# The second adaptive part is loaded and worked off ahead of the second chunk's rows, and products with high weight parts stand ahead of those with low weight parts

## The chip, the cores and the metric

The kernel runs on one core of a Trainium2 chip (trn2). The metric is the device time of one execution in microseconds. Lower is better. All times below are in microseconds from the start of the span unless another unit is named.

## What is computed

One step of a hybrid encoder layer. 1024 prompt rows and 8 x 16 sample rows of 1024 elements (1152 rows, nine tiles of 128) are layer-normalised, scaled and shifted by an adaptive modulation, and projected; then come windowed attention, a pooling mixer, gates and an output projection. Only the front is touched by the change:

```
mod = jax.nn.silu(c) @ w_ada + b_ada
shift, scale, gate = jnp.split(mod, 3, axis=-1)
h = (_layer_norm(x) * (1.0 + scale[:, None, :].astype(jnp.float32))
     + shift[:, None, :].astype(jnp.float32)).astype(x.dtype)
proj = h @ w_in
```

## The kernel before

The program is written out engine by engine; each engine runs its list in the order in which it stands, and semaphores are the only order between engines. A product in float32 quality is made of three products of shorter numbers: a weight block `w` is split in `w_hi` and `w_lo = w - w_hi`, the activation `h` in `h_hi` and `h_lo`, and `w_hi*h_hi`, `w_lo*h_hi` and `w_hi*h_lo` add up in one PSUM bank.

The 1152 rows are three chunks of 384 columns (chunk 0 is row tiles 0 to 2, chunk 1 tiles 3 to 5, chunk 2 tiles 6 to 8). The depth of 1024 is eight slices k of 128. The modulation comes in parts: part a gives shift and scale for slices 2a and 2a+1, and needs 2 MB of `w_ada`, loaded as two halves into `wada[a]`. So a pair of slices of a chunk can be multiplied when its rows have been loaded, normalised and transposed and its part of the modulation is there.

For each part: `ada(a)` on TensorE (L539) multiplies by the conditioning, `evac_ada(a)` on ScalarE (L875) moves the result out of PSUM, `select(a)` on TensorE (L548) turns it, and `modulation(a)` on VectorE (L1054) writes scale and shift. For each chunk: `x_stats(t)` on VectorE (L1027 to L1035, five instructions a tile), `inv_std(t)` on GpSimd (L1314, L1317), `normalise(t)` on ScalarE (L867), all for the three row tiles. For each slice of each chunk: `x_transpose` on TensorE (three transposes, L568), `h_full` on VectorE (L1078, writes `hx`), `h_high` on ScalarE (L888) and `h_low` on GpSimd (L1331). The order in which slices are transposed is the table `T_ORDER`; the other lists use the same numbering.

While rows still arrive, TensorE works on four units at once: the blocks K and V (weight blocks 0 and 1) for chunks 0 and 1. `high_pair(c, a)` makes the products of `h_hi` for both blocks and slices 2a and 2a+1 (L595 with `w_hi`, L596 with `w_lo`, in turn); `low_pair(c, a)` those of `h_lo` (L608). `w_lo` of block 0 is made on GpSimd (L1322), that of block 1 on VectorE (`w_low(1)`, L1043). `keep_busy(n)` (L624) multiplies n times on zeroes, into a bank that nobody reads. From unit 6 on (L645 to L647) the weight blocks follow each other with three products a slice.

SyncE issues all transfers on one queue, in this order: conditioning, row tiles 0 to 2, small tables, `w_ada` part 0, weight blocks 0 and 1, row tiles 3 to 5, `w_ada` parts 1 to 3, row tiles 6 to 8, then later weights.

Of the kernel before, what the change touches and what calls it, by code (L numbers as in the profile page):

```python
# [42 lines left out]
CW = TOK // NCH  # L43
# [92 lines left out]

T_ORDER = [("p", c, k) for a in range(4) for c in range(2) for k in (2 * a, 2 * a + 1)]
T_ORDER += [("s", 2, 0)] + [("p", 2, k) for k in range(4)] + [("s", 2, 1)] + [("p", 2, k) for k in range(4, KT)]  # L140

HI_ORDER = T_ORDER[:16] + [T_ORDER[m] for m in (17, 16, 18, 19, 20, 22, 21, 23, 24, 25)]
# [54 lines left out]
def hybrid_step(nc, x_all, cT_d, bT_d, w_ada, w_in, w_out, w_pool, pscale_d, sinkp_d, sinks_d, kcT, vc, kc_tail, vc_tail,  # L197
# [170 lines left out]
    with block as block:  # L368
# [3 lines left out]
        def _(sp):  # L372
            sp.dma_start(cT[:], cT_d).then_inc(ld_c, 16)

            def load_ada(a):
                for h in range(2):
                    k = slice(KT // 2 * h, KT // 2 * (h + 1))
                    sp.dma_start(wada[a][:, k, :], w_ada[a][:, k, :]).then_inc(ld_ada[a][h], 16)

            def load_x(t):  # L380
                sp.dma_start(xs[:, t, :], x_all[t]).then_inc(ld_x[t], 16)

            def load_w(b):
                if b >= RAW:
                    sp.wait_ge(whi_done, b - RAW + 1)
                    w_low_done(sp, b - RAW)
                sp.dma_start(w_raw[:, b % RAW], w_in[b]).then_inc(ld_w[b % RAW], 16)
# [38 lines left out]
            load_ada(0)  # L426
            load_w(0)
            load_w(1)
            load_x(3)
            load_x(4)  # L430
            load_x(5)
            load_ada(1)
            load_ada(2)
            load_ada(3)
            load_x(6)
# [83 lines left out]
        def _(pe):  # L519
# [57 lines left out]
            def weights_ready(b):  # L577
                pe.wait_ge(whi_done, b + 1)
                w_low_done(pe, b)

            def high_products(n, slices, taus=()):

                kind, j, c = UNITS[n]
                bank = unit_bank(n)
                b = block_of(n)
                w = b % 2
                taus = list(taus)
                if slices[0] == 0:
                    wait_bank(n)
                    weights_ready(b)  # L590
                for k in slices:
                    if c == 2 and k % 4 == 0:
                        pe.wait_ge(hhi_done, hi_count(("s", 2, k // 4)))
                    pe.wait_ge(hhi_done, hi_count(("p", c, k)))
                    pe.matmul(bank[:, 0:CW], w_hi[:, w, k, :], h_hi[:, c, k, :], start=(k == 0), stop=False)  # L595
                    pe.matmul(bank[:, 0:CW], w_lo[:, w, k, :], h_hi[:, c, k, :], start=False, stop=False)  # L596
                    if taus:
                        x_transpose(taus.pop(0))

# [12 lines left out]
            def high_pair(c, a):  # L612
                for n in (2 * c, 2 * c + 1):
                    high_products(n, (2 * a, 2 * a + 1))

            def low_pair(c, a):
                for n in (2 * c, 2 * c + 1):
                    low_products(n, (2 * a, 2 * a + 1))

            def keep_busy(count):  # L620

                pe.wait_ge(consts_v, 1)
                for _ in range(count):
                    pe.matmul(proj_ps[:, 2, :], vnew[:, 0, :], vnew[:, 4:8, :].rearrange("p c d -> p (c d)"), start=True, stop=True)  # L624
# [166 lines left out]
            keep_busy(1)  # L791
            high_pair(0, 0)
            low_pair(0, 0)
            keep_busy(2)
            ada(1)
            x_transpose(2, 3)
            select(1)
            x_transpose(4, 5)
            high_pair(1, 0)
            low_pair(1, 0)  # L800
            ada(2)
            x_transpose(6, 7)
            select(2)
            high_pair(0, 1)
            x_transpose(8, 9)
            high_pair(1, 1)
            low_pair(0, 1)
            x_transpose(10, 11)
            ada(3)
            low_pair(1, 1)  # L810
# [53 lines left out]
        def _(act):  # L864
# [104 lines left out]
            w_high(0)  # L969
            w_high(1)  # L970
            h_high(0, 1)
            normalise(3)
            normalise(4)
            normalise(5)
            evac_ada(1)
            h_high(2, 3, 4, 5)
            evac_ada(2)
            h_high(6, 7, 8, 9, 10, 11)
            evac_ada(3)
# [36 lines left out]
        def _(dve):  # L1016
# [20 lines left out]
            def x_stats(t):  # L1037
                dve.wait_ge(ld_x[t], 16)
                stats(t, xs[:, t, :])
# [181 lines left out]
            x_stats(2)  # L1221
            modulation(0)
            h_full(0, 1)
            x_stats(3)
            w_low(1)
            x_stats(4)
            x_stats(5)
            h_full(2, 3)
            modulation(1)
            h_full(4, 5, 6, 7)  # L1230
            modulation(2)
            h_full(8, 9)
# [69 lines left out]
        @block.gpsimd  # L1302
        def _(pool):
            steps = [0]

            def link(ins):
                steps[0] += 1
                ins.then_inc(pool_step, 1)
                pool.wait_ge(pool_step, steps[0])

            def inv_std(t):

                pool.wait_ge(stats_done, t + 1)
                power = pool.tensor_tensor(rstd[:, t:t + 1], veps[:, t:t + 1], mhalf[:], ALU.pow)  # L1314
                if t < TILES:
                    link(power)
                    power = pool.tensor_tensor(nmr[:, t:t + 1], nmu[:, t:t + 1], rstd[:, t:t + 1], ALU.mult)  # L1317
                power.then_inc(rstd_done, 1)

            def w_low(b):  # L1320
                pool.wait_ge(whi_done, b + 1)
                pool.tensor_tensor(w_lo[:, b % 2], w_raw[:, b % RAW], w_hi[:, b % 2].bitcast(F32), ALU.subtract).then_inc(wlo_done, 1)  # L1322

            def h_low(*which):
                for i in which:
                    x = LOW_ORDER[i]
                    _, c, k = x
                    pw = CW if c < 2 else PW2
                    pool.wait_ge(hx_done, T_ORDER.index(x) + 1)
                    pool.wait_ge(hhi_done, hi_count(x))  # L1330
                    pool.tensor_tensor(h_lo[:, c, k, 0:pw], hx[:, i % HX, 0:pw], h_hi[:, c, k, 0:pw].bitcast(F32), ALU.subtract).then_inc(hlo_p, 1)  # L1331

            def window_sums(s, part):


                g = GROUPS[s]
                if s == 0 and part == 0:
                    pool.wait_ge(rope_done, 15)
                    link(pool.memset(uext[:, 0:HIST], 0.0))
                pool.wait_ge(act_free, freed_count(unit_index("u", g, 1 + part))[1])  # L1340
                if part:
                    pool.wait_ge(ld_hist, 16 * (s + 1))
                elif s:
                    pool.wait_ge(unit_done, unit_index("z", GROUPS[s - 1], NCH - 1) + 1)
                src, lag = uext, 1
                for m in range(g + 1):
                    dst = sA if m % 2 == 0 else sB

                    end = HIST + 2 * CW - (lag - 1)
                    a, b = (end, UW) if part else (2 * lag - 1, end)  # L1350
                    ins = pool.tensor_tensor(dst[:, a:b], src[:, a:b], src[:, a - lag:b - lag], ALU.add)
                    if m < g or not part:
                        link(ins)
                    src, lag = dst, 2 * lag
                if part:
                    ins.then_inc(sum_done, 1)

            pool.wait_ge(consts_v, 1)
            inv_std(0)
            inv_std(1)  # L1360
            inv_std(2)
            w_low(0)
            h_low(0, 1)
            inv_std(3)
            inv_std(4)
            inv_std(5)
            h_low(*range(2, 10))
            inv_std(6)
            h_low(10, 11)
            inv_std(7)  # L1370
            inv_std(8)
            h_low(*range(12, len(LOW_ORDER)))
            for b in range(len(DVE_LOW) + 1, NBLK):

                s = (b - 12) // 2 if b < NBLK - 1 else 3
                if b >= 12 and (b % 2 == 0):
                    window_sums(s, 0)
                w_low(b)
                if b >= 12 and (b % 2 == 0):
                    window_sums(s, 1)  # L1380
            window_sums(3, 0)
            window_sums(3, 1)
            for k in POOL_WO:
                pool.wait_ge(whi_done, NBLK + k + 1)
                pool.tensor_tensor(wo_lo[:, k, :], w_out_raw(k), wo_hi[:, k, :].bitcast(F32), ALU.subtract).then_inc(wlo_done, 1)
            for t in range(TILES):
                if t + 1 < TILES:
                    pool.wait_ge(mhi_done, t + 2)
                    pool.tensor_tensor(m_lo[:, (t + 1) % 2], mixed[:, :, P * (t + 1):P * (t + 2)], m_hi[:, (t + 1) % 2].bitcast(F32),  # L1389
                                       ALU.subtract).then_inc(mlo_p, 1)  # L1390
                inv_std(TILES + t)
# [109 lines left out]
```

## Time and profile before

| | |
|---|---|
| median of 3 runs | 455.32 us (454.21 to 456.14) |
| profiled execution, its own time | 454.26 us |
| its span | 452.5 us |
| TensorE (PE) busy | 430.8 us, 95% of the span |
| VectorE / ScalarE / GpSimd busy | 269.9 / 126.5 / 131.0 us |
| first product of a weight block with rows | 18.68 |
| first product of unit 6, when the start is over | 67.99 |

The start is a race between transfers and the small steps that turn rows into operands; after it TensorE has work without a break for long stretches. "Busy" of TensorE counts pipelined matmuls whose ends are modelled, so the distance from the start of one matmul to that of the next is the safer measure; the chain of waits gives it.

### The profile page before, as it was taken

The numbers are of one execution on the slowest core, as the hardware profiler recorded it, in microseconds if no ns is written. First come the engines' busy times: TensorE is split into PE (matmuls) and PEld (weight loads), VectorE is DVE, ScalarE is ACT, GpSimd is POOL, SyncE is SP. The second block draws the span as 40 slices with busy tenths as digits, with TensorE's granted clock in tenths as the row PEclk, the third lists the DMA queues.
The fourth block names the chain that finished last, engine by engine and source line by source line (L and its number), as shares of the span: only waits on it lengthen the run. The fifth ranks groups of instructions, "written<-read, shape, count | busy, mean of one in ns | idle before, by whom it ended". The sixth has DMA issues, their size and how long they took to land.

```text
span 452.5 us, 6743 instructions
## 1 busy us (share of the span) xinstructions
PE 430.8 (95%) x2612; PEld 369.4 (82%) x2612; DVE 269.9 (60%) x534; ACT 126.5 (28%) x309; POOL 131.0 (29%) x102
## 2 busy tenths in 40 slices
PE   5699989999999999999999999999998999999993
PEld 2358978989999998879879988898956778888883
DVE  6536793411146676355774664676646887888875
ACT  3355532221110003344333433432463100000000
POOL 2546542201222220562234032222052333333300
PEclk9999999999999999999999999999999999999997
DMA  8999400607113210110101010120614022222231
GB/s 298 416 420 391 205 1 1 234 0 291 46 49 121 65 46 7 46 33 24 53 8 48 5 48 8 46 54 3 191 36 151 1 93 94 93 93 94 93 129 58
DMA packets 22545, 46.30 MB, mean 102 GB/s; under 512 B 11089, under 2 KB 13649, under 8 KB 21202
## 3 DMA queue, kind: packets, MB, share of 16 engines
q1 hardware_dynamic: 22514, 45.88, 28.6%
q8 instruction: 21, 0.34, 0.3%
q14 instruction: 10, 0.08, 0.0%
HBM read 40.61 MB, written 6.17 MB: 103 GB/s over the span
## 4 chain that ended last, share of the span: by engine, by line
PE 83%; DVE 8%; ACT 4%; issue 2%; DMA 2%; SPq 1%; POOL 1%; DVEq 0%; ACTq 0%
PE proj_ps L645 13%; PE proj_ps L647 13%; PE proj_ps L646 13%; PE proj_ps L781 8%; PE proj_ps L783 7%; PE proj_ps L782 7%; PE s_ps L539 2%; PE s_ps L681 2%; PE t_ps L710 2%; DMA wada<-w_ada 2%; PE proj_ps L608 2%; PE proj_ps L595 2%; ACT Pb L948 1%; PE t_ps L568 1%; PE proj_ps L596 1%
## 5 line engine op out<-in xcount | busy, mean ns | idle before, releaser
L645 PE MATMUL proj_ps<-h_hi,w_hi 128*128 128x384 f32 x384 | 132.9, 346 | 0.0
L647 PE MATMUL proj_ps<-h_hi,w_lo 128*128 128x384 f32 x384 | 129.1, 336 | 0.0
L646 PE MATMUL proj_ps<-h_lo,w_hi 128*128 128x384 f32 x384 | 129.1, 336 | 0.0
L1322 POOL TENSOR_TENSOR w_lo<-w_raw,w_hi 128x1024 fp32r<-128x1024 f32 x16 | 41.3, 2579 | 157.3 <-ACT w_hi L894 157.3
L645 PEld LDWEIGHTS proj_ps<-h_hi,w_hi 128*128 128x128 f32 x384 | 72.2, 188 | 4.2 <-issue 2.2
L646 PEld LDWEIGHTS proj_ps<-h_lo,w_hi 128*128 128x128 f32 x384 | 72.3, 188 | 0.9
L647 PEld LDWEIGHTS proj_ps<-h_hi,w_lo 128*128 128x128 f32 x384 | 72.2, 188 | 0.0
L781 PE MATMUL proj_ps<-wo_hi,m_hi 128*128 128x512 f32 (+1 forms) x152 | 58.6, 386 | 1.5 <-DVE mixed L1125 1.5
L783 PE MATMUL proj_ps<-wo_hi,m_lo 128*128 128x512 f32 (+1 forms) x152 | 58.4, 384 | 0.0
L782 PE MATMUL proj_ps<-wo_lo,m_hi 128*128 128x512 f32 (+1 forms) x152 | 58.4, 384 | 0.0
L1120 DVE SCALAR_TENSOR_TENSOR mixed<-th,proj_ps 128x384 f32<-128x384 f32 x24 | 13.3, 553 | 49.9 <-ACT th L908 49.9
L781 PEld LDWEIGHTS proj_ps<-wo_hi,m_hi 128*128 128x128 f32 x152 | 28.6, 188 | 7.8 <-issue 1.6
L1314 POOL TENSOR_TENSOR rstd<-veps,mhalf 128x1 f32<-128x1 f32 x18 | 9.9, 549 | 83.9 <-DVE veps L1035 83.8
L783 PEld LDWEIGHTS proj_ps<-wo_hi,m_lo 128*128 128x128 f32 x152 | 28.6, 188 | 6.2
L782 PEld LDWEIGHTS proj_ps<-wo_lo,m_hi 128*128 128x128 f32 x152 | 28.6, 188 | 6.1
L894 ACT ACTIVATE w_hi<-w_raw 128x1024 fp32r<-128x1024 f32 x18 | 18.9, 1058 | 36.1 <-PE proj_ps L647 33.9
L948 ACT ACTIVATE Pb<-s_ps,negm 128x192 f32<-128x192 f32 (+3 forms) x72 | 28.0, 399 | 0.0
L961 ACT ACTIVATE m_hi<-mixed 128x1024 fp32r<-128x1024 f32 x9 | 9.5, 1059 | 64.0 <-PE proj_ps L783 61.7
L1331 POOL TENSOR_TENSOR h_lo<-hx,h_hi 128x384 fp32r<-128x384 f32 (+1 forms) x24 | 23.6, 1004 | 12.2 <-DVE hx L1078 9.8
L908 ACT ACTIVATE th<-proj_ps 128x384 f32<-128x384 f32 x24 | 11.8, 490 | 54.8 <-PE proj_ps L647 54.8
L1297 DVE SCALAR_TENSOR_TENSOR yr<-yr,rstd,lnB 128x1024 f32<-128x1024 f32 (+1 forms) x10 | 25.8, 2589 | 0.3
L1389 POOL TENSOR_TENSOR m_lo<-mixed,m_hi 128x1024 fp32r<-128x1024 f32 x8 | 23.4, 2924 | 8.2 <-ACT m_hi L961 8.2
(157 smaller groups left out, 611.6 us busy)
## 6 DMA issues: line engine op xcount, KB each, us to landing
w_raw<-w_in SPq DMA_DIRECT2D x18, 512.0 KB, 4.1
wada<-w_ada SPq DMA_DIRECT2D x8, 1024.0 KB, 17.4
xs<-x_all SPq DMA_DIRECT2D x9, 512.0 KB, 11.7
xf<-x_all SPq DMA_DIRECT2D x9, 512.0 KB, 4.1
wada_late<-w_ada SPq DMA_DIRECT2D x2, 2048.0 KB, 8.3
y_out<-yr SPq DMA_DIRECT2D x8, 512.0 KB, 2.9
wo_raw<-w_out SPq DMA_DIRECT2D x4, 512.0 KB, 3.3
wo_rest<-w_out SPq DMA_DIRECT2D x4, 512.0 KB, 8.8
```

The costliest lines, as they stand in the source:

```text
L645: pe.matmul(bank[:, 0:CW], w_hi[:, w, k, :], hi, start=(k == 0), stop=False)
L646: pe.matmul(bank[:, 0:CW], w_hi[:, w, k, :], lo, start=False, stop=False)
L647: mm = pe.matmul(bank[:, 0:CW], w_lo[:, w, k, :], hi, start=False, stop=(k == KT - 1))
L781: pe.matmul(o, m_hi[:, t % 2, k, :], wo_hi[:, k, w], start=(k == 0), stop=False)
L782: pe.matmul(o, m_hi[:, t % 2, k, :], wo_lo[:, k, w], start=False, stop=False)
L783: mm = pe.matmul(o, m_lo[:, t % 2, k, :], wo_hi[:, k, w], start=False, stop=(k == KT - 1))
L894: act.activation(w_hi[:, b % 2], w_raw[:, b % RAW], ACT.Copy).then_inc(whi_done, 1)
L948: e = act.activation(Pb[:, i % 2, j, 0:nk], src, ACT.Exp, bias=negm[:, i % 2, j:j + 1], scale=SCALE, accum_out=rs[:, i % 2, j:j + 1])
L1297: dve.scalar_tensor_tensor(r[:, w], r[:, w], rstd[:, TILES + t:TILES + t + 1], lnB[:, w], ALU.mult, ALU.add).then_inc(yb_done, 1)
L1322: pool.tensor_tensor(w_lo[:, b % 2], w_raw[:, b % RAW], w_hi[:, b % 2].bitcast(F32), ALU.subtract).then_inc(wlo_done, 1)
L1331: pool.tensor_tensor(h_lo[:, c, k, 0:pw], hx[:, i % HX, 0:pw], h_hi[:, c, k, 0:pw].bitcast(F32), ALU.subtract).then_inc(hlo_p, 1)
L1389: pool.tensor_tensor(m_lo[:, (t + 1) % 2], mixed[:, :, P * (t + 1):P * (t + 2)], m_hi[:, (t + 1) % 2].bitcast(F32), ALU.subtract).then_inc ...
```

## The change

Six edits, on all queues of the start:

- `T_ORDER` takes slices 0 to 3 of chunk 0, then slices 0 to 3 of chunk 1 (before: slices 0, 1 of both chunks, then 2, 3 of both).
- SyncE issues part 1 of `w_ada` behind the weight blocks and ahead of row tiles 3 to 5.
- `high_pair` makes the `w_hi` products of both units first and waits for `w_lo` only then; for chunk 2 the two still stand in turn.
- TensorE's list works off the second pair of slices of chunk 0 ahead of everything of chunk 1, and `keep_busy(2)` becomes two single ones at other places.
- ScalarE empties part 1 and makes slices 2, 3 of `h_hi` ahead of normalising tiles 3 to 5; GpSimd makes slices 2, 3 of `h_lo` ahead of `inv_std(3)`.
- VectorE makes `w_low(1)`, `modulation(1)` and slices 2, 3 of `hx` ahead of the statistics of tiles 3 to 5.

```
-T_ORDER = [("p", c, k) for a in range(4) for c in range(2) for k in (2 * a, 2 * a + 1)]
+T_ORDER = [("p", c, k) for c in range(2) for k in range(4)] + [("p", c, k) for a in (4, 6) for c in range(2) for k in (a, a + 1)]
 @@ sync
             load_w(1)
+            load_ada(1)
             load_x(3)
             load_x(4)
             load_x(5)
-            load_ada(1)
 @@ high_products
-                    weights_ready(b)
+                    pe.wait_ge(whi_done, b + 1)
+                    if c == 2:
+                        w_low_done(pe, b)
...
-                    pe.matmul(bank[:, 0:CW], w_lo[:, w, k, :], h_hi[:, c, k, :], start=False, stop=False)
+                    if c == 2:
+                        pe.matmul(bank[:, 0:CW], w_lo[:, w, k, :], h_hi[:, c, k, :], start=False, stop=False)
 @@ high_pair
+                for n in (2 * c, 2 * c + 1):
+                    b = block_of(n)
+                    w_low_done(pe, b)
+                    for k in (2 * a, 2 * a + 1):
+                        pe.matmul(unit_bank(n)[:, 0:CW], w_lo[:, b % 2, k, :], h_hi[:, c, k, :], start=False, stop=False)
 @@ TensorE's list
             low_pair(0, 0)
-            keep_busy(2)
+            x_transpose(2, 3)
             ada(1)
-            x_transpose(2, 3)
             select(1)
+            keep_busy(1)
+            high_pair(0, 1)
+            low_pair(0, 1)
             x_transpose(4, 5)
-            high_pair(1, 0)
-            low_pair(1, 0)
+            keep_busy(1)
             ada(2)
             x_transpose(6, 7)
+            high_pair(1, 0)
             select(2)
-            high_pair(0, 1)
             x_transpose(8, 9)
             high_pair(1, 1)
-            low_pair(0, 1)
+            low_pair(1, 0)
 @@ ScalarE's list
+            evac_ada(1)
+            h_high(2, 3)
             normalise(3)
             normalise(4)
             normalise(5)
-            evac_ada(1)
-            h_high(2, 3, 4, 5)
+            h_high(4, 5)
 @@ VectorE's list
             h_full(0, 1)
+            w_low(1)
+            modulation(1)
+            h_full(2, 3)
             x_stats(3)
-            w_low(1)
             x_stats(4)
             x_stats(5)
-            h_full(2, 3)
-            modulation(1)
             h_full(4, 5, 6, 7)
 @@ GpSimd's list
-            h_low(0, 1)
+            h_low(0, 1, 2, 3)
             inv_std(3)
             inv_std(4)
             inv_std(5)
-            h_low(*range(2, 10))
+            h_low(*range(4, 10))
```

TensorE's list before, from the `h_lo` products of chunk 0's first pair (L608) to the first products of chunk 1 (into `s_ps`, the bank of K for chunk 1); `wada_59` is part 1:

```order
L608 MATMUL proj_ps<-h_lo,w_hi 128x384 x4
L624 MATMUL proj_ps<-vnew 128x512 x2
L539 MATMUL s_ps<-wada_59,cpad 32x512 x8
L568 MATMUL t_ps<-ident,xs 128x128 x6
L548 MATMUL o_ps<-sel,part 128x9 x4
L568 MATMUL t_ps<-ident,xs 128x128 x6
L595 MATMUL s_ps<-h_hi,w_hi 128x384
L596 MATMUL s_ps<-h_hi,w_lo 128x384
```

The same place after the change, to the start of part 2 (`wada_60`); L632 is `keep_busy`, L597, L622 and L611 are the products with `w_hi`, with `w_lo` and of `h_lo`:

```order
L611 MATMUL proj_ps<-h_lo,w_hi 128x384 x4
L568 MATMUL t_ps<-ident,xs 128x128 x6
L539 MATMUL s_ps<-wada_59,cpad 32x512 x8
L548 MATMUL o_ps<-sel,part 128x9 x4
L632 MATMUL proj_ps<-vnew 128x512
L597 MATMUL proj_ps<-h_hi,w_hi 128x384 x4
L622 MATMUL proj_ps<-h_hi,w_lo 128x384 x4
L611 MATMUL proj_ps<-h_lo,w_hi 128x384 x4
L568 MATMUL t_ps<-ident,xs 128x128 x6
L632 MATMUL proj_ps<-vnew 128x512
L539 MATMUL s_ps<-wada_60,cpad 32x512 x8
```

The second pair of chunk 0 now stands between the selection of part 1 and the next six transposes, which are the first of chunk 1; nothing stands between `ada(1)` and its selection any more.

VectorE's list before, from slices 0, 1 of `hx`, with the semaphores that each row waits for; `ld_x3` is the landing of row tile 3:

```order
L1078 TENSOR_SCALAR hx<-t_ps,s1T,shT 128x384 [waits xt_done,mod_done] x2
L1027 BN_STATS bnst<-xs 128x6 [waits ld_x3]
L1028 BN_STATS bnst<-xs 128x6
L1033 BN_AGGR mv<-bnst 128x2 [waits dve_step]
L1034 TENSOR_SCALAR nmu<-mv 128x1 [waits dve_step]
L1035 TENSOR_SCALAR veps<-mv 128x1
L1043 TENSOR_TENSOR w_lo<-w_raw,w_hi 128x1024 [waits whi_done]
```

and after the change:

```order
L1088 TENSOR_SCALAR hx<-t_ps,s1T,shT 128x384 [waits xt_done,mod_done] x2
L1053 TENSOR_TENSOR w_lo<-w_raw,w_hi 128x1024 [waits whi_done]
L1064 SCALAR_TENSOR_TENSOR shT<-o_ps,bT 128x18 [waits sel_done]
L1064 SCALAR_TENSOR_TENSOR s1T<-o_ps,bT 128x18
L1088 TENSOR_SCALAR hx<-t_ps,s1T,shT 128x384 [waits xt_done,mod_done] x2
L1037 BN_STATS bnst<-xs 128x6 [waits ld_x3]
L1038 BN_STATS bnst<-xs 128x6
```

`w_lo` of block 1 moved ahead of one set of statistics; the modulation of part 1, which waits for the selection on TensorE (`sel_done`), and the next two `hx` moved ahead of all three sets.

## Rows read from the trace of the kernel before

**Rows 1.** The page's first part: busy time, share and instructions of each engine.

```profile
PE 430.8 (95%) x2612; PEld 369.4 (82%) x2612; DVE 269.9 (60%) x534; ACT 126.5 (28%) x309; POOL 131.0 (29%) x102
```

**Rows 2.** Busy time by stretch: stretch, length, engines, granted clock, DMA share, GB/s.

```profile
9.20:14.00 4.80, 1.59 (x16) 0.34 (x16) 0.63 (x4) 2.43 (x2) 0.74 (x2) 1.00 0.99 413
17.05:21.25 4.20, 1.57 (x7) 1.10 (x7) 4.13 (x10) 1.09 (x3) 4.20 (x3) 1.00 1.04 424
21.25:24.65 3.40, 3.40 (x9) 2.59 (x9) 2.71 (x10) 2.25 (x2) 2.25 (x6) 0.50 1.01 419
30.00:50.00 20.00, 19.96 (x139) 15.81 (x138) 12.17 (x31) 9.28 (x16) 12.47 (x17) 1.00 1.01 397
```

**Rows 3.** The chain that ended last, in order of time: start, length, what.

```profile
19.61 1.22 issue
...
22.09 1.28 PE proj_ps L608 x4
23.37 2.43 PE proj_ps L624 x4
25.80 1.85 PE s_ps L539 x16
...
28.46 0.97 PE o_ps L548 x8
29.43 0.71 PE t_ps L568 x6
...
39.60 0.69 PE proj_ps L608 x4
```

**Rows 4.** TensorE in order of time: start, length, what, idle before and releaser.

```profile
16.17 1.10 PE L624 MATMUL proj_ps<-vnew 128*128 128x512 f32 x2
...
58.77 0.44 PE L568 MATMUL t_ps<-ident,xs 128*128 128x128 f32 x2 [0.44 <-DVE hx L1078]
...
61.54 0.44 PE L595 MATMUL proj_ps<-h_hi,w_hi 128*128 128x384 f32 x1 [0.82 <-ACT h_hi L888]
...
67.99 0.34 PE L645 MATMUL proj_ps<-h_hi,w_hi 128*128 128x384 f32 x1
```

**Rows 5.** VectorE in order of time.

```profile
4.75 0.69 DVE L1027 BATCH_NORM_STATS2 bnst<-xs 128x6 f32<-128x512 f32 x1 [1.04 <-DMA xs<-x_all]
...
9.76 0.14 DVE L1035 TENSOR_SCALAR veps<-mv 128x1 f32<-128x1 f32 x1
16.35 0.18 DVE L1054 SCALAR_TENSOR_TENSOR shT<-o_ps,bT 128x18 f32<-128x18 f32 x1 [6.45 <-PE o_ps L548]
...
17.82 0.68 DVE L1027 BATCH_NORM_STATS2 bnst<-xs 128x6 f32<-128x512 f32 x1
...
19.51 1.22 DVE L1043 TENSOR_TENSOR w_lo<-w_raw,w_hi 128x1024 fp32r<-128x1024 f32 x1
```

**Rows 6.** ScalarE in order of time.

```profile
10.83 1.24 ACT L867 ACTIVATE xs<-xs,nmr,rstd 128x1024 f32<-128x1024 f32 x1 [0.44 <-POOL nmr L1317]
...
27.72 0.60 ACT L875 ACTIVATE part<-s_ps 128x512 f32<-128x512 f32 x1 [1.45 <-PE s_ps L539]
28.95 1.11 ACT L888 ACTIVATE h_hi<-hx 128x384 fp32r<-128x384 f32 x2 [0.63 <-DVE hx L1078]
```

**Rows 7.** GpSimd in order of time, its `w_lo` of block 0.

```profile
16.22 2.35 POOL L1322 TENSOR_TENSOR w_lo<-w_raw,w_hi 128x1024 fp32r<-128x1024 f32 x1 [5.43 <-ACT w_hi L894]
```

**Rows 8.** GpSimd L1331: count, shortest/median/longest ns, first and last start.

```profile
L1331 POOL TENSOR_TENSOR h_lo<-hx,h_hi x24: 727/1008/2087, 18.5 to 62.3; 128x384 fp32r<-128x384 f32 x16, 128x256 fp32r<-128x256 f32 x8
```

**Rows 9.** SyncE's issues; then tile 5 and part 1's second half: KB, us to landing.

```profile
6.32 1.66 SPq L381 DMA_DIRECT2D xs<-x_all  x3
8.03 5.50 SPq L378 DMA_DIRECT2D wada<-w_ada  x6
xs<-x_all SPq DMA_DIRECT2D x1, 512.0 KB, 12.5
wada<-w_ada SPq DMA_DIRECT2D x1, 1024.0 KB, 16.4
```

## The prediction, made before the changed kernel had run

> **What bounds the kernel now.** The first view is the busy time by engine [rows 1]: TensorE works 95% of the span, so whatever delays TensorE's list in the start delays the end, as long as nothing later waits for anything but TensorE's own round trips. The second is busy time by stretch [rows 2]: between 30 and 50 TensorE idles 0.04 of 20 us, so work that it gets earlier or later there moves everything behind it. The loose time lies ahead of 26. There the chain [rows 3] goes: a wait of 1.22 at 19.61 for `w_lo` of block 1, which VectorE makes from 19.51 to 20.73 [rows 5]; the `h_lo` products 22.09 to 23.37; two `keep_busy` of 2.43; `ada(1)` from 25.80. The second half of part 1 had landed by then: issued at about 8.5, landing 16.4 later, 24.9 [rows 9]. The stretches also show the clock: from 21.25 to 24.65 it was 0.50 of full, that is 1.2 instead of 2.4 GHz, after 4.2 us in which TensorE was busy 1.57 [rows 2]. These 3.4 us did the work of 1.7. After 30 two waits are left in the start, 0.44 and 0.82 [rows 4], and unit 6 begins at 67.99. I follow the changed lists up to that point, since everything behind it is the same work in the same order.
>
> **Part by part: up to the selection of part 1.** The landings follow the issues. Three row tiles are 1.57 MB, at the 419 to 424 GB/s of [rows 2] 3.7 us; part 1 moves ahead by that, to 24.9 - 3.7 = 21.2, and tile 5 falls back from about 19.9 (issued near 7.4, 12.5 to landing [rows 9]) to 24.9.
>
> The pair (0, 0): `w_hi` products no longer wait for `w_lo`, and VectorE's `w_lo` begins near 17.8, where the statistics stood [rows 5]. But the pair ends with `h_lo` products, and GpSimd makes these one after the other: 16.22 + 2.35 for its own `w_lo` [rows 7], then two `h_lo` of 1.01, one of which took 2.09 [rows 8], 1.08 more, just while VectorE made its `w_lo`. That overlap stays, only with another GpSimd instruction in it. So the second `h_lo` is there at 16.22 + 2.35 + 1.01 + 2.09 = 21.7, as before; without the hold it would be 20.6. Three products of 0.17 (four take 0.69 [rows 3]) end at 22.2, at half clock at 22.7; before it was 23.37. The Trainium skill, "SBUF — State Buffer", section "SBUF: two separate sides", says that VectorE and GpSimd share a port pair that one instruction holds to its end while the other is blocked. By it either engine may be the one held here; by its absence 1.1 us would go from the sum.
>
> Then six transposes (0.71 [rows 3]) and `ada(1)` (1.85) run at once, since part 1 landed at 21.2; two `keep_busy` are gone from here (2.43). `ada(1)` to the start of its selection is no longer covered by transposes: from 27.65 to the end of ScalarE's 0.60 at 27.72 [rows 6] and a hand-over, 0.74. The selection takes 0.97 [rows 3]. Call its end S. At full clock: 22.2 + 0.71 + 1.85 + 0.74 + 0.97 = 26.5. With half clock up to 24.65 as before: 22.7, 24.1, 26.2, S = 27.9. Before it was 29.43. So this part gains 1.5 to 2.9.
>
> **The rows of chunk 1.** Here the change loses it. On VectorE the three sets of statistics now stand behind `modulation(1)`, which waits for S, and behind two `hx`; the time between 19 and S, in which they ran before, it idles. From S: hand-over 0.03; modulation and two `hx` 1.47 (16.35 to 17.82 [rows 5]); three sets 5.15 (4.75 to 9.90 [rows 5]); then GpSimd's root and ScalarE's normalising of the last tile 2.17 (9.90 to 12.07 [rows 5, 6]); hand-over 0.1; four transposes 0.47. Chunk 1's first six transposes end at S + 9.4, which is 35.9 or 37.3. Before they ended at 30.14 [rows 3].
>
> What covers this on TensorE: `keep_busy`, and the pair (0, 1). Its `h_hi` come at S + 1.5 and S + 2.1 (two in 1.11 [rows 6]), its `h_lo` at S + 2.6 and S + 3.6 (1.01 each [rows 8]); with three products it is done at S + 4.1. From there to S + 8.8 TensorE has two transposes. `ada(2)` is loaded by then, but stands behind.
>
> **From there to unit 6.** Before it was 67.99 - 30.14 = 37.85. Of that the pair (0, 1) is done already: 12 products of 0.1725, 2.07. One `keep_busy` comes in, 1.10 [rows 4]. Leaves 36.9. Unit 6 begins at 72.8 or 74.2, 4.8 or 6.2 later. Other edits of this stretch (the order of `w_hi` and `w_lo` products, `high_pair(1, 0)` ahead of the selection) keep the count of products and hide under TensorE's own work; cost nothing, and if a cover failed, one round trip of VectorE and ScalarE, some 1.2. The two waits of 0.44 and 0.82 may go or stay: 0 to 1.26 back, I take half.
>
> **The clock at the late wait.** Not in the trace. Nearest: after 4.2 us with 1.57 busy the clock stood at half for 3.4 us, 1.7 lost; after 4.8 us with 1.59 busy, 9.2 to 14.0, it stayed full [rows 2]. The late wait has far less work in it than either, so I take the fall: +1.7. Zero is kept as the bound. The Trainium skill, "TensorE: Matmul & The Clock Gate", section "HAM oscillation — how this bites in real kernels", names one unbroken idle gap as what brings the slow clock back; the gaps here would be 1.6, 1.3 and 1.6, parted by single transposes, so by it the clock may hold and the 1.7 go. The trace speaks against it: before 21.25 the gaps were below 1.7 as well, and it fell.
>
> **Sum.** 4.8 to 6.2, plus 1.7, less 0.6: 5.9 to 7.3, middle 6.6. The profiled execution's own 454.26 becomes 460.9. The median of the runs lies 1.06 above that execution, so 461.9.
>
> **Rivals.** (1) The clock holds through the late wait: 4.8 to 6.2 less 0 to 1.26, middle 4.9, median 460.2. For it speaks the stretch 9.2 to 14.0. (2) The other side, faster: chunk 1's rows don't hold TensorE up. Then six transposes end at S + 4.9 instead of S + 9.4, and the late wait with its clock is gone. With S at its floor, set by the landing alone (21.2 + half of `ada(1)` 0.93 + 0.74 + 0.97 = 23.8), unit 6 begins at 23.8 + 4.9 + 36.9 = 65.6, 2.4 early: 452.9, and with the two waits 451.7. It decides at one point: tile 5 normalised by S + 4.1, so statistics begun some 3 us before S. Against it stands VectorE's list, where they come behind S. (3) The change doesn't bring part 1 earlier, since transfers share the engines: it lands at 24.9 as before, S is 27.5 or more, the rows' wait the same: 461 to 463. Against it: landings in the order of issue [rows 9]. (4) S at its floor, because GpSimd's `h_lo` come without the hold and the clock stays up, but the rows' wait stays: 23.8 + 9.4 + 36.9 = 70.1, 2.1 late, less 0 to 1.26: 456.1 to 457.4, no change that can be told.
>
> **How the numbers follow.** About 0.5%, 2.3 us, is what a measurement of this kernel tells from no change. Forecast 0.64, (1) 0.18, (2) 0.03, (3) 0.06, (4) 0.09. Slower holds forecast, (1) and (3): 0.88; same is (4): 0.09; faster (2): 0.03. The range begins with the low sum, 4.8 - 1.26 = 3.5, 458.9, and a little under it, 458.6; it ends with the high sum 7.9 without any wait given back, 463.2, and 0.8 for an early half clock that lasts longer, since TensorE's loose stretch ends 0.9 later than before (21.7 for 20.83): 464.0. Left out are (2), (4) and a tail, 2 in 10.
>
> **What the profile after would show.** Right: part 1's second half landing near 21; the selection of part 1 ending at 26.5 to 28; VectorE idle from about 19.5 to S, then statistics from S + 1.5; TensorE with waits of over 1 us for ScalarE's normalised rows (`xs`), 4 to 5 us in all, ending near 36 to 37; a second stretch with clock 0.50 behind it; unit 6 at 72 to 76 instead of 67.99, and the same distance at the end. Wrong, if the first products of chunk 1 came before 33 (before: 30), if the waits of the tail shrank by as much as the start grew, or if the statistics ran before the selection.

## The result and the profile after the change

The changed kernel takes 461.49 us (median of 5 runs, 460.68 to 462.61) where the kernel before takes 455.34 (454.21 to 456.14): a ratio of 1.0143, 95% interval 1.0117 to 1.0169. Forecast were 461.9 and a range of 458.6 to 464.0. The profiled execution took 461.89, its span is 460.1, so the two profiles stand 7.6 apart and the medians 6.15; the single runs of either kernel differ by up to 2 us.

Where the 7.6 arise is told by the first products of the steady part, unit 6 and what follows. One line's instructions, with shortest/median/longest duration in ns and first and last start, of the kernel before:

```profile
L645 PE MATMUL proj_ps<-h_hi,w_hi x384: 335/336/633, 68.0 to 336.1; 128*128 128x384 f32 x192
```

and the same line after the change:

```profile
L653 PE MATMUL proj_ps<-h_hi,w_hi x384: 335/336/633, 75.6 to 343.7; 128*128 128x384 f32 x192
```

The first starts 7.6 later, the last 7.6 later, and the span is 7.6 longer: all of it is lost before 76 and nothing comes back or is added later.

In the chain that ended last after the change (start, length, what), the start reads:

```profile
13.81 1.06 PE s_ps L539 x8
...
23.32 1.90 PE s_ps L539 x16
...
25.89 1.07 PE o_ps L548 x8
...
34.54 1.25 ACT xs L876
...
35.83 1.12 PE t_ps L568 x4
36.95 1.71 PE proj_ps L632 x2
38.66 3.34 PE s_ps L539 x16
```

Part 1's multiplication starts at 23.32 instead of 25.80 and its selection ends at 26.96 instead of 29.43 [rows 3], although the whole start ran 0.34 late in this execution (13.81 for 13.47 at the second half of `ada(0)`). Up to here the change wins 2.5. Then the chain runs through ScalarE's normalising to the last transposes, and `keep_busy` and `ada(2)` take 1.71 and 3.34, the latter 1.8 times the 1.85 of [rows 3].

VectorE in order of time (start, length, what, idle before and its releaser) shows what was waited for:

```profile
18.17 1.83 DVE L1053 TENSOR_TENSOR w_lo<-w_raw,w_hi 128x1024 fp32r<-128x1024 f32 x1
26.99 0.18 DVE L1064 SCALAR_TENSOR_TENSOR shT<-o_ps,bT 128x18 f32<-128x18 f32 x1 [6.99 <-PE o_ps L548]
...
28.47 0.69 DVE L1037 BATCH_NORM_STATS2 bnst<-xs 128x6 f32<-128x512 f32 x1
...
33.47 0.14 DVE L1045 TENSOR_SCALAR veps<-mv 128x1 f32<-128x1 f32 x1
```

It idles 6.99 until the selection, and only then makes the statistics of tiles 3 to 5, 28.47 to 33.6. On TensorE that becomes three waits for ScalarE's `xs`, and at the end of the start the two waits of before are there again [rows 4], as long as they were:

```profile
32.85 0.30 PE L568 MATMUL t_ps<-ident,xs 128*128 128x128 f32 x1 [1.35 <-ACT xs L876]
34.15 0.33 PE L568 MATMUL t_ps<-ident,xs 128*128 128x128 f32 x1 [1.01 <-ACT xs L876]
35.83 1.12 PE L568 MATMUL t_ps<-ident,xs 128*128 128x128 f32 x4 [1.35 <-ACT xs L876]
...
66.42 0.44 PE L568 MATMUL t_ps<-ident,xs 128*128 128x128 f32 x2 [0.43 <-DVE hx L1088]
...
69.19 0.45 PE L597 MATMUL proj_ps<-h_hi,w_hi 128*128 128x384 f32 x1 [0.83 <-ACT h_hi L897]
```

Busy time by stretch (stretch, length, then PE, PEld, DVE, ACT, POOL, the granted clock, DMA share, GB/s) shows the clock. The early stretch, half in [rows 2], stays full; the late one falls:

```profile
21.25:22.00 0.75, 0.23 (x2) 0.12 (x2) 0.00 (x0) 0.00 (x0) 0.57 (x1) 1.00 1.03 410
...
24.00:25.00 1.00, 1.00 (x12) 0.13 (x4) 0.00 (x0) 0.00 (x0) 0.00 (x0) 1.00 1.06 438
...
34.00:35.00 1.00, 0.33 (x1) 0.14 (x1) 0.00 (x0) 0.56 (x2) 0.43 (x2) 0.90 0.97 393
35.00:36.00 1.00, 0.17 (x1) 0.17 (x2) 0.00 (x0) 0.78 (x1) 0.00 (x0) 0.50 1.02 406
...
40.00:41.00 1.00, 1.00 (x8) 0.20 (x4) 0.00 (x0) 0.00 (x0) 0.00 (x0) 0.50 0.99 399
41.00:42.00 1.00, 1.00 (x9) 0.07 (x2) 0.00 (x0) 0.00 (x0) 0.00 (x0) 0.68 1.04 418
```

0.50 of full, 1.2 GHz, lasts from about 34.8 to 41.6.

### The profile page after: what moved, and what is told of

Same layout as the page of the kernel before. It is cut to its first block, busy times and chain, and to the rows that moved or that the text cites. A ratio compares the mean times of both kernels' runs of the same rounds, so it can differ in the third digit from the quotient of the medians.

```text
span 460.1 us, 6743 instructions
## 1 busy us (share of the span) xinstructions
PE 433.7 (94%) x2612; PEld 368.9 (80%) x2612; DVE 270.7 (59%) x534; ACT 126.7 (28%) x309; POOL 131.0 (28%) x102
## 4 chain that ended last, share of the span: by engine, by line
PE 81%; DVE 9%; ACT 4%; issue 2%; DMA 2%; POOL 1%; SPq 1%; DVEq 0%; ACTq 0%; POOLq 0%
PE proj_ps L653 13%; PE proj_ps L655 13%; PE proj_ps L654 13%; PE proj_ps L789 7%; PE proj_ps L791 7%; PE proj_ps L790 7%; PE s_ps L539 3%; PE s_ps L689 2%; PE t_ps L718 2%; DMA wada<-w_ada 2%; PE t_ps L568 2%; ACT Pb L957 1%; PE proj_ps L611 1%; PE proj_ps L642 1%; PE proj_ps L597 1%
## 5 line engine op out<-in xcount | busy, mean ns | idle before, releaser
L789 PEld LDWEIGHTS proj_ps<-wo_hi,m_hi 128*128 128x128 f32 x152 | 28.6, 188 | 7.8 <-issue 1.6
L791 PEld LDWEIGHTS proj_ps<-wo_hi,m_lo 128*128 128x128 f32 x152 | 28.6, 188 | 6.2
L790 PEld LDWEIGHTS proj_ps<-wo_lo,m_hi 128*128 128x128 f32 x152 | 28.6, 188 | 6.2
## 6 DMA issues: line engine op xcount, KB each, us to landing
wada<-w_ada SPq DMA_DIRECT2D x8, 1024.0 KB, 16.2
```

The costliest lines, as they stand in the source:

```text
L789: pe.matmul(o, m_hi[:, t % 2, k, :], wo_hi[:, k, w], start=(k == 0), stop=False)
L790: pe.matmul(o, m_hi[:, t % 2, k, :], wo_lo[:, k, w], start=False, stop=False)
L791: mm = pe.matmul(o, m_lo[:, t % 2, k, :], wo_hi[:, k, w], start=False, stop=(k == KT - 1))
```

## The experiments

Theory: the plan to bring part 1 forward wins some 2.5 us, and loses more because the rows of chunk 1 now wait behind the selection on VectorE's list; the wait costs once as such and once more through the clock. Rivals: the rows are late because their transfers moved; the clock costs nothing; another edit is the culprit. Three sets of kernels ran, each set beside its own runs of the kernel before; ratios are to those. Medians of before were 456.20, 454.89 and 455.23, so differences of medians across sets are uncertain by about 1 us. Unit 6 and places are read from each kernel's profiled execution, which is one run and need not lie near the median.

### The changed kernel again

> The changed kernel itself once more, beside the runs of this set, since the kernel before ran 0.9 slower in the first set of experiments than beside the changed kernel. Expected: 5.5 to 7.5 over the kernel before of this set, with three waits for xs between 31 and 36.

Measured: 461.16 to 454.89, ratio 1.0128 (1.0085 to 1.0171). The loss stands. In this profile the clock was low at two other stretches:

```profile
28.00:32.00 4.00, 3.53 (x11) 3.25 (x12) 3.86 (x12) 1.61 (x3) 2.89 (x5) 0.58 1.01 414
32.00:36.00 4.00, 1.56 (x7) 0.88 (x6) 1.31 (x5) 2.94 (x3) 1.26 (x4) 0.93 1.00 408
36.00:40.00 4.00, 4.00 (x22) 1.30 (x20) 1.34 (x2) 1.05 (x2) 1.96 (x2) 0.64 1.03 412
```

The same program, and the fall already after the wait behind the selection, then a second one. Unit 6 began at 74.1. Of the three waits for `xs` that were expected two are there, 1.02 and 1.35: the pair ahead, at half clock, ran into the time of the first.

### Statistics ahead of the modulation

```
             w_low(1)
-            modulation(1)
-            h_full(2, 3)
             x_stats(3)
             x_stats(4)
             x_stats(5)
+            modulation(1)
+            h_full(2, 3)
```

ScalarE: `evac_ada(1)`, `normalise(3)`, `normalise(4)`, `h_high(2, 3)`, `normalise(5)`. GpSimd: `inv_std(3)` to `inv_std(5)` ahead of slices 2, 3 of `h_low` again. Transfers as in the changed kernel.

> The changed kernel with one thing undone: VectorE makes the statistics of tiles 3 to 5 ahead of the modulation of part 1 again (ScalarE's and GpSimd's lists follow: tiles 3 and 4 normalised ahead of slices 2, 3 of h_hi). Theory (the rows of chunk 1 wait behind the selection on VectorE's list): statistics start as the tiles land, near 22 to 25, tile 5 is normalised near 30.8 instead of 35.8, TensorE's waits for xs go from 3.7 to under 1, the clock stays full, unit 6 begins near 68.2 instead of 75.6, and the time falls by about 7.4 to 454 (453.3 to 455.5). Rival (the rows come too late because their transfers moved behind part 1): the wait stays whatever VectorE's order, unit 6 near 74, time 459.5 to 461.5.

Measured: 457.12, ratio 1.0031 (1.0003 to 1.0058); 4.4 under the changed kernel's first median (5.1 by the two ratios, each to its own set), 7.4 were expected. TensorE in its profile, and the clock of one stretch:

```profile
29.43 1.91 PE L597 MATMUL proj_ps<-h_hi,w_hi 128*128 128x384 f32 x4 [1.23 <-ACT h_hi L897]
...
33.32 0.81 PE L568 MATMUL t_ps<-ident,xs 128*128 128x128 f32 x6
...
28.00:32.00 4.00, 2.77 (x8) 2.27 (x8) 1.37 (x4) 2.61 (x4) 2.71 (x4) 0.68 1.01 416
```

The transposes run without any wait for `xs`, 2.5 ahead of the changed kernel's last four at 35.83; the rival, by which the transfers alone hold the rows up, falls for these lists. What is short of the 7.4 (unit 6 began at 70.4, 68.2 was expected) went mostly to the pair ahead: its products wait 1.23 for `h_hi`, since the third set of statistics now delays the modulation, and run at half clock (0.68 on average from 28 to 32). The wait moved to a smaller place, it didn't vanish.

### `ada(2)` into the wait

```
-            x_transpose(4, 5)
-            keep_busy(1)
             ada(2)
+            x_transpose(4, 5)
+            keep_busy(1)
```

> The changed kernel with part 2's multiplication put ahead of the first six transposes of chunk 1 on TensorE, into its late wait. Theory (TensorE is held up there while work that is ready stands behind): the 1.85 of ada(2), 3.3 at half clock, goes into the wait: time 459.6, and if the clock holds because of it 456.8. Rival (the delay is set by another engine further on): 461 to 462.

Measured: 457.25, ratio 1.0037 (1.0009 to 1.0066), 4.2 under the changed kernel, inside what was expected. The transposes still end with the rows:

```profile
31.13 1.92 PE L539 MATMUL s_ps<-wada,cpad 128*32 128x512 f32 x16
32.99 0.33 PE L568 MATMUL t_ps<-ident,xs 128*128 128x128 f32 x1
33.86 0.33 PE L568 MATMUL t_ps<-ident,xs 128*128 128x128 f32 x1 [0.55 <-ACT xs L876]
35.54 0.65 PE L568 MATMUL t_ps<-ident,xs 128*128 128x128 f32 x4 [1.35 <-ACT xs L876]
```

35.54 for 35.83, which is the shift of this execution's start: the rows come when they came, and 1.92 of work that stood behind is done meanwhile. The clock still falls, later and for less (0.57 from 36 to 40). That profile took 458.39, the second longest of the ten; the median lies near the lower forecast, whose condition, a clock that holds, this profile does not have. What the clock did in the other runs is known by its mean alone, 0.989 to 0.994.

### Products on zeroes in the wait

```
             low_pair(0, 1)
+            keep_busy(4)
             x_transpose(4, 5)
```

> The changed kernel with four more products on zeroes, 0.86 each at full clock, ahead of the first six transposes of chunk 1: 3.5 us of filler inside a wait of 4.8, which writes nothing that is read. Theory (5.9 us of work at half clock behind the wait cost 2.9): the clock stays at 1.00 through the wait, the transposes start as before near 35.8, and the time falls by 2.5 to 3 to about 458.7. Rival (the slow stretch costs nothing, TensorE would wait for operands there anyway): 461 to 462. If the filler outlasts the wait, the transposes start later than 36.

Measured: 459.40, ratio 1.0092 (1.0061 to 1.0122), 2.1 under the changed kernel's first median and 1.8 under its second, less than the 2.5 to 3 that were expected. The intervals of the ratios overlap at their ends; the single runs hardly do, 458.57 to 460.71 here and 460.33 to 462.61 for the changed kernel. The profiled execution is 1.3 later than the changed kernel's at the first pair (part of the first `ada` at half clock) and 0.65 later at the selection, so places are to be read with that off (the last two rows are busy time by stretch):

```profile
31.97 3.60 PE L632 MATMUL proj_ps<-vnew 128*128 128x512 f32 x8
35.40 0.38 PE L568 MATMUL t_ps<-ident,xs 128*128 128x128 f32 x2
36.48 0.66 PE L568 MATMUL t_ps<-ident,xs 128*128 128x128 f32 x4 [0.69 <-ACT xs L877]
36.97 1.02 PE L632 MATMUL proj_ps<-vnew 128*128 128x512 f32 x2
37.92 1.92 PE L539 MATMUL s_ps<-wada,cpad 128*32 128x512 f32 x16
...
32.00:36.00 4.00, 3.79 (x11) 1.58 (x9) 2.12 (x9) 3.30 (x3) 1.55 (x5) 1.00 0.98 396
36.00:40.00 4.00, 3.52 (x24) 1.33 (x25) 1.26 (x2) 1.55 (x4) 1.71 (x2) 1.00 1.03 413
```

Work that computes nothing makes the kernel faster: `ada(2)` takes 1.92 again instead of 3.41, and the clock is 1.00 from 32 to 40. That measures what the half clock behind the wait costs, about 2, by itself, and the rival by which it costs nothing falls.

### The order of products and the early `w_lo` alone, and the early `w_lo` by itself

Both on the kernel before. The first takes `high_products` and `high_pair` of the changed kernel, and both have

```
             h_full(0, 1)
-            x_stats(3)
             w_low(1)
+            x_stats(3)
             x_stats(4)
```

> The kernel before with one part of the change alone: products with w_hi ahead of those with w_lo for chunks 0 and 1, and VectorE's w_lo of block 1 ahead of the statistics of tile 3. Order of transfers and of all else as before. Theory: the first pair ends near 22.3 instead of 23.4, held by GpSimd's two h_lo; two keep_busy end near 24.1; ada(1) then waits for its landing at 24.9, 0.9 ahead of before: time 454.4, unit 6 near 67.1. Rival (the early wait is covered by the landing of part 1 anyway, to the last): 455.3, no change.

> e4_products_alone once more, beside e9_rows_and_ada2 on the same chip. Expected as measured: ratio 0.996 to the kernel before. If this falls to 1.000, the gain of the early w_lo was the luck of one set.

> The kernel before with VectorE's w_lo of block 1 ahead of the statistics of tile 3, and nothing else. Theory (the early wait of 1.22 was for this w_lo; the order of products only fills time that GpSimd's h_lo set): the low products of the first pair end near 22.3 as in e4_products_alone, time as there, 453.6 (2.5 under the kernel before at most). Rival (the order of the products brings the gain): no change from the kernel before.

Measured: 453.58, ratio 0.9961 (0.9934 to 0.9989); again 453.76, 0.9963 (0.9947 to 0.9978); `w_lo` by itself 454.01, 0.9962 (0.9936 to 0.9989). All three are faster than the kernel before, by 0.4%, and not to be told from each other: the early `w_lo` on VectorE brings the gain, and the order of products adds nothing that shows. TensorE in the first one's profile:

```profile
21.56 0.80 PE L611 MATMUL proj_ps<-h_lo,w_hi 128*128 128x384 f32 x3 [0.51 <-POOL h_lo L1339]
22.19 1.88 PE L632 MATMUL proj_ps<-vnew 128*128 128x512 f32 x4
24.00 1.06 PE L539 MATMUL s_ps<-wada,cpad 128*32 128x512 f32 x8
25.63 1.06 PE L539 MATMUL s_ps<-wada,cpad 128*32 128x512 f32 x8 [0.56 <-DMA wada<-w_ada]
```

and its clock:

```profile
21.25:25.00 3.75, 3.44 (x15) 1.37 (x15) 3.35 (x12) 2.25 (x2) 1.88 (x6) 1.00 1.01 415
```

The pair ends at 22.2, as GpSimd's `h_lo` allow; the two `keep_busy` take 1.81 from start to start instead of 2.43 [rows 3], since the clock doesn't fall in this execution; and `ada(1)` waits 0.56 for its second half. The landing of part 1 is then the bound of this place. In the profile of the repeat the clock did fall here (0.67 from 21.25 to 25), and that execution, 454.68, is the longest of its nine: the early `w_lo` doesn't exclude the fall.

What the early `w_lo` gains comes through the clock, as far as the record shows. At full clock the stretch 21.25 to 24.65 of the kernel before [rows 2] would be 1.7 shorter, and its `ada(1)` would start near 24.1 (an estimate: 25.80 less 1.7), where it starts at 24.00 here; from there the landing sets the time. And the lists of runs, each run with its mean granted clock, say the same. Of the 70 runs of the kernel before in the three sets 45 have a mean clock under 0.990, of the 29 runs with the early `w_lo` measured here none. At 0.990 to 0.992 the kernel before takes 454.6 on average (14 runs) and these take 454.4 (6 runs); from 0.994 up it takes 453.2 (8 runs) and these 453.9 (17 runs). At equal clock no gain is left. So the wait of 1.22 itself seems to be covered by the landing, as the first rival has it; the gain came all the same, from a clock that fell less. No run holds the clock fixed, so this is argued from the lists and not shown by an experiment.

### Part 1 ahead of the rows, on the lists of before

As the first of these three, with `load_ada(1)` ahead of `load_x(3)`; TensorE's list is that of before, so chunk 1 is transposed right after `ada(1)`.

> As e4_products_alone (the kernel before with the order of products and VectorE's early w_lo), and part 1 of w_ada transferred ahead of tiles 3 to 5, all engines' lists otherwise as before. Theory (bringing part 1 forward buys nothing while the rows of chunk 1 pay for it): ada(1) no longer waits and ends near 26.0, tile 5 lands near 25, its statistics end near 27.6 and it is normalised near 29.8; the transposes of chunk 1 end near 30.3 instead of 27.4; 2.9 over e4_products_alone, near 456.5, and up to 459.4 if the clock falls in that wait. Rival (the place of part 1 in the queue is harmless, only VectorE's list did the damage): as e4_products_alone, 453.6.

Measured: 459.40, ratio 1.0091 (1.0063 to 1.0119), 5.8 over the same kernel with the old transfers, the upper end of what was expected. Its profiled execution is its lowest of eight (457.11) and shows the mechanism, not the size:

```profile
25.46 1.92 PE L539 MATMUL s_ps<-wada,cpad 128*32 128x512 f32 x16
27.31 0.59 PE L568 MATMUL t_ps<-ident,xs 128*128 128x128 f32 x2
29.25 0.66 PE L568 MATMUL t_ps<-ident,xs 128*128 128x128 f32 x4 [1.35 <-ACT xs L875]
29.75 1.15 PE L548 MATMUL o_ps<-sel,part 128*128 128x9 f32 x8
30.75 1.52 PE L568 MATMUL t_ps<-ident,xs 128*128 128x128 f32 x6
```

`ada(1)` doesn't wait any more, the rows do, and the six transposes behind take 1.52, at half clock. So the moved transfers are harmful by themselves as long as nothing else is put into the time that they open. How much of the 5.8 is the wait and how much the clock stays open; the runs' mean granted clock was 0.977 to 0.988 here, against 0.990 to 0.996 with the old transfers.

### Statistics first, without `keep_busy`

> As e1_stats_first, without the keep_busy ahead of ada(2). Theory (nothing to wait for is left there, so it stands on the path): 0.9 under e1_stats_first, near 456.2, which is no better than the kernel before. Rival (it keeps the clock up for what follows): as e1_stats_first or slower, with a granted clock of 0.50 later.

Measured: 456.79, ratio 1.0030 (1.0006 to 1.0055), where 1.0031 was measured with it. Between the two theories it is inconclusive: 0.9 was to go and nothing did. Its profile has what the rival asks for:

```profile
28.00:32.00 4.00, 2.57 (x7) 2.27 (x8) 1.37 (x4) 2.61 (x4) 2.71 (x4) 0.59 1.02 420
32.00:36.00 4.00, 4.00 (x20) 3.02 (x23) 1.34 (x2) 0.52 (x1) 0.00 (x0) 0.56 1.00 409
```

but the clock was half in that stretch in the profile with `keep_busy` too, up to about 32.8 (0.90 from 32 to 36), and one execution of each doesn't settle it.

### The plan, mended

The changed kernel with three things moved: on VectorE `x_stats(3)`, `x_stats(4)`, `modulation(1)`, `h_full(2, 3)`, `x_stats(5)`; ScalarE as in the first mend, GpSimd with `inv_std(5)` behind slices 2, 3; on TensorE `ada(2)` ahead of `x_transpose(4, 5)` and no `keep_busy` there.

> The changed kernel mended at the place that the first experiments named: statistics of tiles 3 and 4 ahead of the modulation of part 1 on VectorE and that of tile 5 behind slices 2, 3 of hx (ScalarE and GpSimd follow), and ada(2) ahead of the first transposes of chunk 1 on TensorE, without the keep_busy there. Theory (the plan itself, part 1 first, is worth about what it costs once the rows no longer wait): first pair of chunk 0's second slices ends near 31.1, ada(2) near 33, tile 5 normalised near 32.6, transposes done near 33.7, unit 6 near 67.4 to 68.4, time 1.5 to 2.5 under the kernel before and level with e4_again. Rival (the rows come too late in any order, since their transfers moved): TensorE still waits over 2 us for xs, time at or over the kernel before.

Measured: 455.87, ratio 1.0004 (0.9984 to 1.0024): level with the kernel before, and 2.1 behind the order of products with the early `w_lo` (453.76 beside it). TensorE:

```profile
31.12 1.92 PE L539 MATMUL s_ps<-wada,cpad 128*32 128x512 f32 x16
32.98 0.87 PE L568 MATMUL t_ps<-ident,xs 128*128 128x128 f32 x6
34.37 1.13 PE L568 MATMUL t_ps<-ident,xs 128*128 128x128 f32 x6 [0.52 <-DVE hx L1087]
```

No wait for `xs`, the clock at 1.00 up to 80, and unit 6 from 68.5; this execution, 454.66, is the shortest of its ten. With the transfers as in the changed kernel, 5.6 of the loss are gone by the lists alone, so most of it came of lists that did not fit the moved transfers. The 2.1 that remain against the order of products with the early `w_lo` are what the plan still costs; where they arise was not traced. The order table and TensorE's new list were not run with the old transfers, so what they do by themselves is not known. A gain of 1.5 to 2.5 was expected besides, and isn't there: the six transposes start at 32.98 as worked out, but unit 6 follows at 68.5 where 67.4 to 68.4 was expected and where the kernel before had 68.0. Of that, 0.52 is the wait for `hx` in the last row, which the transposes ahead used to cover; the rest is left open.

## Why the prediction was right, point by point

**Landing of part 1.** Forecast 21.2. The second half was issued at 7.06 and took 14.2, so 21.3. Right. The third row tile took 16.2 from about 8.8, 25.0 where 24.9 was worked out.

```profile
wada<-w_ada SPq DMA_DIRECT2D x1, 1024.0 KB, 14.2
...
xs<-x_all SPq DMA_DIRECT2D x1, 512.0 KB, 16.2
```

**The first pair, bound by GpSimd.** Forecast: the second `h_lo` as late as before, 21.7, one of GpSimd's instructions held while VectorE makes `w_lo`. GpSimd after the change:

```profile
16.57 2.36 POOL L1332 TENSOR_TENSOR w_lo<-w_raw,w_hi 128x1024 fp32r<-128x1024 f32 x1 [5.42 <-ACT w_hi L903]
18.88 2.94 POOL L1341 TENSOR_TENSOR h_lo<-hx,h_hi 128x384 fp32r<-128x384 f32 x2
```

They end at 21.82, or 21.5 without the late start of 0.34. Right, and both engines were held in turn: VectorE's `w_lo` took 1.83 instead of 1.22 [rows 5] and ended 1.07 after GpSimd's ended, GpSimd's two `h_lo` took 2.94 where two of the median of [rows 8] are 2.02. That is what the Trainium skill, "SBUF — State Buffer", section "SBUF: two separate sides", describes, one instruction holding the shared pair to its end.

**End of the selection.** Forecast 26.5 or 27.9, by the clock; measured 26.96, 26.6 without the late start. The full-clock branch came true; the middle of the two, which went into the sum, was 0.6 too late.

**The rows of chunk 1.** Forecast: VectorE idle till the selection, statistics from S + 1.5, transposes ended at S + 9.4. Measured: idle 6.99, statistics from S + 1.5, ended at 36.95, S + 10.0. The difference is the clock: four transposes took 1.12 instead of 0.47. One sentence there was wrong in words: what ended at 30.14 before were the slices 2, 3 of chunk 0; chunk 1's first six had ended at 28.46. The order table changed which six come third. The sum sets six transposes against six and the pair (0, 1) against itself, so no number hung on it. The waits for `xs` came to 3.7 in all, where the list of signs had 4 to 5.

**The clock at the late wait.** Forecast +1.7, zero as the other bound. It fell, and cost more: 0.65 at the transposes, 0.85 at `keep_busy` (1.71, where at full clock four take 3.43 in the kernel with the filler, 0.86 each), 1.5 at `ada(2)` (3.34 for 1.85), 3.0 together. This is the term that was mis-sized. It was taken from a stretch in which TensorE had 3.4 us at half clock; here it lasted from 34.8 to 41.6, though TensorE worked without a break from 35.83 on. The 1.10 that the sum has for the `keep_busy` itself was in turn 0.24 too much. Filling the wait gave about 2 back. The rule cited from "TensorE: Matmul & The Clock Gate" in the Trainium skill, one unbroken idle gap, doesn't fit: the gaps were 1.35, 1.01 and 1.35, parted by single transposes, and in the repeat the clock fell first near 28.6, ahead of these gaps and behind two of 0.72 and 0.66.

**The two waits of the tail.** Half of 1.26 was taken off. They stayed, 0.43 and 0.83, as long as before and as much later as TensorE. The bound "nothing back" was the right one.

**The sum.** Own time +6.6 forecast, +7.6 measured. The selection was put 0.6 too late, but this execution as a whole started 0.34 late; the clock was put 1.3 too low, the `keep_busy` 0.24 too high, and 0.6 was taken off for waits that stayed. These come to 1.4 more, where 1.0 more was measured; the difference of 0.4 was not traced. To the median 1.06 was added, since the profiled execution of before lay that far below its own; the one of after lies 0.4 above its median. So the difference of the medians, 6.15, came out under that of the profiles, and 461.9 lies closer to 461.49 than its parts deserve: that closeness is luck, the mechanism and the size of the loss are not.

**The rivals.** That the clock holds did not happen in either profile, but was made to happen by the filler: 459.4 to 461.2 and 461.5. The faster case would have needed the rows ready; where the lists allowed that, the kernel came level with the one before and not under it. Transfers landed in order, so the third is out. The fourth needed the selection to end at 23.8, with `h_lo` that are not held; they were held, 2.94 for 2.02, and it ended at 26.96.

## What to carry to other kernels

When a transfer is moved forward, list what moves back by the same bytes, and on each engine's list what stands behind the first wait for the moved data: here VectorE idled 7 us in front of a semaphore, though the statistics behind it could have begun at 22.79, where they begin in the profile with the statistics ahead. A wait of TensorE can cost more than its length: in this start the clock fell in or after it, and work that is ready, even products on zeroes, gained 2 to 4 us when put there. And try each edit alone, and compare the runs at equal clock: of this change the one line that makes `w_lo` earlier is worth 0.4%, was buried under the rest, and gains through the clock, as far as the lists of runs tell, and not by the wait that it takes away.

## What was not expected of the hardware

The place and the length of the half clock differ between executions of one program: 34.8 to 41.6 in one profile of the changed kernel, parts of 28 to 32 and of 36 to 40 in the other. The spread of the kernel before goes with the mean granted clock, as far as the lists of runs go: in the second set its runs lie between 452.61, with 0.998, and 458.13, with 0.982. The two kernels that add the early `w_lo` alone or with the order of products have 0.990 to 0.998 in all runs and spread over 2 us only. Where in a run the clock fell is known for the profiled executions alone.
